# Where three of the units behind the last key head stand in a layer that streams its weights

## What was changed

Of the six own units behind head 11, one goes in front of head 10 and two in front of head 11. The first of the two branch gates named gm ends its units in front of head 11 now; its fold (the transpose out of `part`) is held until head 11 is out, and so is a sigmoid of the gm gates on ScalarE. Join and transposes of the last attention head stand behind the third and last own unit.

```diff
-OWN_BEFORE = (5, 4, 4, 5, 3, 4, 4, 4, 3, 3, 6)
+OWN_BEFORE = (5, 4, 4, 5, 3, 4, 4, 4, 4, 5, 3)
...
     def fold_left(self):
 
-        if self.unfolded is None:
+        if self.unfolded is None or self.unfolded == FIRST["gm"] and ("key_out", LAST_KEY) not in self.at:
             return False
         self.add("fold", self.unfolded)
...
                 if head > LAST_KEY and left == count:
                     self.add("score", HEADS - 1)
-                if head > LAST_KEY and left == count - 4:
+                if head > LAST_KEY and left == 1:
                     self.add("join", HEADS - 1)
                     self.add("weight", PAIRS_OF_MAPS - 1)
...
                         read_out(name, key)
+                        if kind == "gm":
+                            act.wait_ge(used[f"key{LAST_KEY % 2}"], at[("key", LAST_KEY, GROUPS - 1)][f"key{LAST_KEY % 2}"] + 1)
                         nc.scalar.activation(dst.rearrange("p k t -> p (k t)"), src, ACT.Sigmoid).then_inc(used[name], 1)
```

## What the kernel has to compute

```python
h = rms_norm(x, norm_mix[l])
z = h @ w_in[l]
aq, ak, av, mqk, mv, mo, mi, mf, ga, gm = split_cols(z)
att = diff_attention(q, k, v, lam, slopes)       # 8 heads, keys of all 512 tokens
att = rms_norm(att, attn_norm[l]) * (1.0 - lam_init)
hm = mlstm(mq, mk, mv, mi + b_igate, mf + b_fgate)   # 4 heads
hm = rms_norm(hm, mlstm_norm[l]) * jax.nn.sigmoid(mo)
y = jax.nn.sigmoid(ga) * (att @ w_attn_br[l]) + jax.nn.sigmoid(gm) * (hm @ w_mlstm_br[l])
x = x + y @ w_out[l]
# memory cross-attention, then
x = x + jnp.square(jax.nn.relu(hf @ w_up[l])) @ w_down[l]
return rms_norm(x, norm_final[l])
```

## Baseline

| | |
|---|---|
| time, median of 3 runs | 870.54 us (868.75 to 871.98) |
| profiled execution: its time | 872.48 us |
| profiled execution: span of the slowest core (4) | 870.7 us |
| spans of the eight cores | 867.7 to 870.7 us |
| TensorE matmuls busy | 772.8 us (89%) |
| DMA moved | 281.61 MB, mean 323 GB/s |
| DMA rate, best slices of the page | 343 to 347 GB/s |
| DMA rate, slices 9 to 12 of 40 (174 to 261 us) | 287, 276, 231, 291 GB/s |
| chain that ended last, from 584 us on | mostly waits for the weight stream |
| SyncE waited for the last group of a key head, to load into the ring | 118.0 us, 12 times |

### One profiled run, no edit

How to read it: one execution, slowest core, us unless ns; L and a number is a source line. 1 busy time by engine, 2 the same in 40 slices (tenths; PEclk the granted TensorE clock), 3 DMA queues, 4 the chain that set the end, 5 groups by cost and what they waited for, 6 DMA issues and landing times.

```text
span 870.7 us, 8886 instructions; the slowest of 8 cores (867.7 to 870.7 us)
## 1 busy us (share of the span) xinstructions
PE 772.8 (89%) x3850; PEld 396.3 (46%) x3850; DVE 191.1 (22%) x355; ACT 144.9 (17%) x238; POOL 9.6 (1%) x9
## 2 busy tenths in 40 slices
PE   9999999999999999979999999999776866666665
PEld 4456556666656888326455433332122411133333
DVE  4566744332343221251001210100000000000000
ACT  5434422222223222220001010000000100000000
POOL 1000000000000000030000000000000000000000
PEclk9999999999999999999999988888888999999999
DMA  8999989988789999999999999999999999999993
GB/s 273 332 340 339 336 273 329 339 287 276 231 291 339 341 345 324 338 344 342 327 335 346 342 336 327 347 339 344 327 344 343 344 327 343 345 342 332 341 344 138
DMA packets 39782, 281.61 MB, mean 323 GB/s; under 512 B 4416, under 2 KB 4928, under 8 KB 5824
## 3 DMA queue, kind: packets, MB, share of 16 engines
q1 hardware_dynamic: 39312, 278.70, 95.1%
q10 hardware_dynamic: 432, 2.36, 0.8%
HBM read 280.51 MB, written 0.52 MB: 323 GB/s over the span
## 4 chain that ended last, share of the span: by engine, by line
PE 65%; DMA 32%; DVE 1%; ACT 1%; issue 0%; SPq 0%; ACTq 0%
DMA ring<-w_stream 31%; PE acc L829 27%; PE key L894 5%; PE key L896 5%; PE key L895 5%; PE fold L985 3%; PE key L1035 3%; PE key L1051 3%; PE acc L826 2%; PE fold L844 1%; PE aux L966 1%; PE aux L965 1%; PE aux L967 1%; DMA x_raw<-x_all 1%; PE aux L937 1%; DVE mem_ss L1696 1%
## 5 line engine op out<-in xcount | busy, mean ns | idle before, releaser
L829 PE MATMUL acc<-ring,hid 128*64 128x256 f32 (+1 forms) x768 | 126.0, 460 | 67.0 <-DMA ring<-w_stream 64.8
L829 PE MATMUL acc<-ring,normT 128*64 128x512 f32 (+1 forms) x576 | 147.0, 666 | 14.6 <-DMA ring<-w_stream 14.5
L829 PEld LDWEIGHTS acc<-ring,hid 128*64 128x64 f32 x768 | 51.8, 136 | 135.4 <-DMA ring<-w_stream 96.7
L829 PEld LDWEIGHTS acc<-ring,normT 128*64 128x64 f32 x576 | 43.6, 153 | 111.5 <-issue 79.4
L829 PE MATMUL acc<-ring,h_own 128*64 128x512 f32 x384 | 88.5, 599 | 0.0
L894 PE MATMUL key<-xg_hi,w_hi 128*128 128x512 f32 x192 | 77.8, 405 | 0.5 <-DVE xg_lo L1438 0.5
L896 PE MATMUL key<-xg_hi,ring_low 128*128 128x512 f32 x192 | 75.5, 393 | 0.0
L895 PE MATMUL key<-xg_lo,w_hi 128*128 128x512 f32 x192 | 75.2, 392 | 0.0
L829 PEld LDWEIGHTS acc<-ring,h_own 128*64 128x64 f32 x384 | 25.2, 136 | 51.4 <-issue 51.4
L1220 ACT ACTIVATE part<-acc 128x512 f32<-128x512 f32 (+1 forms) x17 | 9.9, 583 | 229.2 <-PE acc L829 229.2
L894 PEld LDWEIGHTS key<-xg_hi,w_hi 128*128 128x128 f32 x192 | 36.0, 188 | 17.9 <-issue 10.8
(11 more groups left out here) (240 smaller groups left out, 679.7 us busy)
## 6 DMA issues: line engine op xcount, KB each, us to landing
ring<-w_stream SPq DMA_DIRECT2D x255, 1024.0 KB, 30.3
x_raw<-x_all SPq DMA_DIRECT2D x4, 1024.0 KB, 13.8
x_nat<-x_rows SPq DMA_DIRECT2D x4, 1024.0 KB, 11.7
memg<-mem_all ACTq DMA_DIRECT2D x2, 1024.0 KB, 14.8
ring<-w_stream SPq DMA_DIRECT2D x2, 512.0 KB, 30.4
x_ext<-x_own SPq DMA_DIRECT2D x1, 608.0 KB, 18.8
choice<-tables SPq DMA_DIRECT2D x1, 274.0 KB, 27.6
dist<-tables SPq DMA_DIRECT2D x1, 256.0 KB, 29.4
```

Of the source, the lines that this page charges most:

```text
L829: ins = nc.tensor.matmul(bank[acc][e * TOK:(e + 1) * TOK, 0:half], src[:, k, :], w[:, e * half:(e + 1) * half], start=k == 0, stop=k == nk ...
```

## Expected

The prediction took the weight stream to set the end, with the matmuls waiting from 584 us. From 870.5 us it took off a 1.3 us net gain and counted the 6 us stall as free: 869.3 us, range 865.5 to 874.0 us.

## Timing with the edit

Change in run time: +0.84%.

| | before | after |
|---|---|---|
| time, median | 870.6 us (868.75 to 871.98) | 878.9 us (876.7 to 879.55) |
| ratio to before | | 1.0084, 95% interval 1.0065 to 1.0104 |
| profiled execution: time / span | 872.48 / 870.7 us | 878.91 / 877.1 us |
| TensorE matmuls busy | 772.8 us | 748.8 us |
| DMA moved, mean rate | 281.61 MB, 323 GB/s | 281.61 MB, 321 GB/s |

The kernel became slower by 8.3 us. The 95% interval keeps no change and any gain out.

The account below looks back on a forecast made before the run.

Parts of the forecast that it names:

- what sets the end: Whole kernel: the weight stream sets the end; from 584 us on the matmuls wait for it, though TensorE is busy earlier.
- the hole that is filled: In front of the end of head 10: 4.4 us of idle DMA, filled by one moved unit for about 1.3 us net.
- The two units in front of head 11: Units moved in front of head 11: find no hole, since x loads already follow the ring's; they keep a busy queue busy.
- The sum itself: Whole kernel: 870.5 us less the net gain of 1.3 us, written as 869.3 us.
- the stall: TensorE behind head 11: x tile about 8 us later, first mix matmul at about 277 us, not 271.0 us; 6 us stall.
- The chain from the scores to the mix: Last head, from `prob` at about 270 us to the first mix matmul: the work itself takes some 6.7 us.
- the slack of the DMA queue: DMA at 330 to 340 us: landing takes 14.5 us against about 8 us, so the 6 us stall just uses it up.
- a short queue: DMA loads at 180 to 250 us: about 8 us to land, compared with 14.5 us at 330 to 340 us.
- the strongest to the other side: Stall of 10 us or more, queue dry at 340 us, time near 875 us; slower by over 0.5% had chance 0.13.

## Review

### Why the prediction was wrong

The prediction was 869.3 us, within 865.5 to 874.0 us, no change; the kernel took 878.9 us against 870.6 us, a ratio of 1.0084 (1.0065 to 1.0104). It gave 0.13 to slower by over 0.5%.

**The main cause.** The first mix matmul behind the last key head starts late, at 278.8 us against 271.4 us on the mean of the eight cores, so the slots of the weight ring come back late through the whole mix stage, and from 320 to 360 us the DMA stands empty for 9.8 us against 0.2 us. The end of the kernel is set by the weight stream, so the 8.3 us are those 9.6 us less the 1.5 us of earlier loading, which they only give back (8.1 us; by the bytes moved up to 400 us the stream is 8.0 us behind). A stall put by hand into the kernel before, with no unit moved, cost 7.9 us (ratio 1.0090). With the units moved but the cut of the x tiles taken out of the way of the last head's scores, the first mix matmul came at 273.7 us, and the loss fell to 3.4 us by the ratio (1.0039) and to 2.5 us by the medians.

**Right: what sets the end, and the hole that is filled.** "So the time falls only where the change fills a stretch in which the DMA stands idle": the unit in front of head 10 was to win 1.3 us, and the traces show 1.5 us there. The two units in front of head 11 were to find no hole, and with the one unit moved alone the whole gain was there. But the gain did not reach the end. At 320 us the stream was 0.45 MB (1.3 us) ahead; then it ran dry, and what had been loaded early did not help, since the next loads had to wait for TensorE's slots. (The sum itself, 870.5 - 1.3, is 869.2 us; 869.3 us was written.)

**Right in kind, short in size: the stall.** The x tile was to come some 8 us later and the first mix matmul at 277 us. On the slowest core the cut started at 269.34 us against 260.01 us, 9.3 us later. About 5.8 us of that is the later issue of the load (255.34 against 249.51 us) and 3.5 us the longer queue ahead of it (14.0 us from issue to the cut, against 10.5 us; 3.1 MB were outstanding at its issue, against 1.7 MB). The Trainium skill, "DMA: Bandwidth & Descriptors", in "Queues, rings and completion order", says that on each DMA engine descriptors are consumed in ring order; the 3.5 us agree with a tile behind more ring loads. The chain from the scores to the mix took 8.4 us and not 6.7 us: the reduction ended at 272.62 us but the exponential started at 273.71 us, behind two loads of ScalarE's tables of 1.28 us with a sigmoid between them, and the transposes took 1.09 us in place of 0.66 us at a lower granted clock. The Trainium skill, "ScalarE: Activation LUTs", in "What ACT_TABLE_LOAD costs", gives about 1283 ns for the load itself; the trace agrees. The mix then began slowly, at that clock: its third cut, which waits for the first mix step, came at 284.07 us against 274.12 us, so 8.55 us had become 9.95 us. On the mean of the eight cores the mix stage ran 9.3 us late, where 6 us had been forecast.

**The step that failed: the slack of the DMA queue.** "That 6 us stall costs nothing as long as the DMA queue outlasts it: at 330 to 340 us a load takes 14.5 us to land, where one in a short queue takes about 8 us." The difference, 6.5 us, was taken for slack. It is not: a stall put into the kernel before, with nothing moved, brought the first mix matmul 4.0 us later and already left 1.8 us empty and cost 1.5 us (2.0 us by the medians). In six kernels, with units moved or without, the stream was behind by the delay of the mix stage less 1.0 to 1.6 us; by the share of 320 to 360 us the slack of the kernel before comes out at 2.5 us (4.3 less 1.8). Either way it is far less than 6.5 us. Counting bytes would have warned: at its lowest point, near 342 us, the queue held 1.4 MB, 4.2 us of transfer, on the mean of the cores, and a load issued into an empty queue moved nothing for 0.9 to 2.3 us. The 8 us of "a short queue" was also no floor: a load with nothing ahead of it landed in 5.9 us. Of the 8.0 us by which the stream fell behind, a stall of 6 us as forecast would have cost 4.4 to 5.0 us with this slack (an estimate from these figures); the rest is the 3.3 us by which the mix stage was later than that. The way that the prediction named as the strongest to the other side (a stall of 10 us or more, the queue dry at 340 us, 875 us) is nearly what happened, and it cost 4 us more than that.

**What stays open.** The two measures of the slack, by bytes and by the DMA share, differ by about 1 us, and why was not tried. Nor was the pair of units in front of head 11 moved alone; that it makes most of the stall is inferred from the runs with one and with three units.

### What to carry to other kernels

Before work is moved ahead in a kernel that streams its weights, look at what that work was covering: here it hid a late tile and a softmax, and its slots came back too late afterwards. The loss shows 50 us behind the stall, in a stretch that the change does not touch, so the DMA share is to be compared over the whole trace. Measure the slack of a stream in bytes issued but not moved, at its lowest point, less the time from an issue to its first packet, and not in the time to landing. What is won ahead of a stretch in which the stream waits for slots is not kept. An instruction that waits for a transfer holds up everything behind it in its engine's queue: putting it behind the work that doesn't need it gave back 5 of the 8 us.

### What the runs showed of the hardware that was not expected

- The time to landing overstates the work ahead of a load. On core 4 of the kernel before, a load issued at 336.73 us had 2.7 MB outstanding with itself, 8.0 us at 340 GB/s, and landed after 13.9 us.
- A load of 1 MB that was issued into an empty queue moved its first packet only 0.9 to 2.3 us later; the one issued at 332.21 us in the changed kernel (core 7) moved nothing up to 334.1 us and landed after 5.9 us.
- A stall of TensorE is paid for twice. After 5.83 us of idle time four transposes took 1.09 us and not 0.66 us, and the granted clock was 0.79 from 270 to 280 us and 0.68 from 280 to 284 us, where before it was 1.00. A mean of 0.68 over four microseconds is 2.6 us at 1.2 GHz and the rest at 2.4 GHz, so the engine was back at 2.4 GHz at about 282.6 us. In the run with the stall alone one own unit took 3.68 us where it takes 1.94 us otherwise.
